# Order of the gate's values and the queries, key moves in two DMAs, and eight slots for x, in an encoder layer on eight cores

## The diff under test

It puts the second half of the gate's values behind the eight query tiles instead of ahead of them, with their weights, and with them the column sums of the spatial weights, the statistics, the reciprocal root (now inside the first attention steps) and the normalization; the spatial products move to later steps. A new column order lets each key or query piece be moved in 2 DMAs instead of 3 or 4. x gets eight slots instead of four, its issues stand between the key moves two by two, and the first six weight tiles are issued between the pieces of the first block. The order of the buffers `Pb` changes, so that the one in the query piece's space is the last of the 12. Left out of the diff: the renamed slot index of ScalarE's copy of a piece, and the calls that go by `SPATIAL`.

```diff
         mixG = uT
-        XS = [V(Z4 + i * 4096, F32, 1024) for i in range(4)]
+        XS = [V(o, F32, 1024) for o in [Z4 + i * 4096 for i in range(4)] + [Z5 + i * 4096 for i in range(4)]]
...
         ZH = [Z1 + 4104 * j + 2736 for j in range(8)]
-        Pb = [V(o, BF16, 2, NB) for o in [ZT + i * 1368 for i in range(6)] + [ZS + 4104] + ZH[0:5]]
+        Pb = [V(o, BF16, 2, NB) for o in [ZT + i * 1368 for i in range(6)] + ZH[0:5] + [ZS + 4104]]
...
             return h[:, j, 0:1024].rearrange("p (a b) -> p a b", a=2)
-        WK, WV, WKR, WQ, WO, WFF = 0, 6, 14, 32, 40, 88
+        WK, WV, WKR, WQ, WO, WFF = 0, 6, 14, 28, 40, 88
         wsrc = [wk_d[t] for t in range(2, 8)]
         wsrc += [wv_d[a, u] for a in range(2) for u in range(4)]
         wsrc += [wk_d[t] for t in range(2)]
-        for a in range(2):
-            wsrc += [wu_d[t] for t in range(4 * a, 4 * a + 4)] + [wgv_d[a, u] for u in range(4)]
-        wsrc += [wq_d[t] for t in range(8)]
+        wsrc += [wu_d[t] for t in range(4)] + [wgv_d[0, u] for u in range(4)] + [wu_d[t] for t in range(4, 8)]
+        wsrc += [wq_d[t] for t in range(8)] + [wgv_d[1, u] for u in range(4)]
...
             return side[a:] if n == 31 else side[a:a + 1 + (n + 1) % 2]
-        def rope_pieces(dst, src, which, c, x0, n):
-            d0 = 64 * c + 48 + 8 * which
+        def placed(dst, src, r0, c, x0, n):
+            d0 = 64 * c + r0
             return dst[d0:d0 + 8, :, x0:x0 + n], src[64 * c:64 * c + 64, 0:n]
-        def rest_pieces(j):
-            out = []
-            for ch in range(16):
-                a0, a1 = max(128 * j, 48 * ch), min(128 * j + 128, 48 * ch + 48)
-                if a0 < a1:
-                    out.append((64 * (ch % 2) + a0 - 48 * ch, ch // 2, a0 - 128 * j, a1 - a0))
-            return out
...
         assert ring_bank["sub", 22] == 0
+        SPATIAL = {24: 0, 8 * 32 + 8: 15}
+        SPATIAL.update({32 * u + 8 + 16 * i: 2 * u - 1 + i for u in range(1, 8) for i in range(2)})
+        SPATIAL_HALO = 8 * 32 + 20
...
             pe.wait_ge(*d_x.at(("halo_x", 1)))
-            for half in range(2):
-                for t in range(4 * half, 4 * half + 4):
-                    if t >= 2:
-                        pe.wait_ge(*d_g.at(("u", t - 2)))
-                    else:
-                        pe.wait_ge(*d_x.at(("cos", 3 - t)))
-                    own_tile((16, 24)[half] + t % 4, t, "u")
-                if half == 1:
-                    pe.wait_ge(*d_g.at(("u", 7)))
-                    pe.wait_ge(*c_in["wsT"].at(0))
-                    for i in range(2):
-                        mm(ps[:, 4 + i, :], onesb, wsTb[:, 4 * i:4 * i + 4, :].rearrange("p a b -> p (a b)"), True, True).then_inc(
-                            *pe_g.mark(("wsum", i)))
-                w = (20, 28)[half]
+            def gate_rows(t):
+                if t >= 2:
+                    pe.wait_ge(*d_g.at(("u", t - 2)))
+                else:
+                    pe.wait_ge(*d_x.at(("cos", 3 - t)))
+                own_tile((16, 24)[t // 4] + t % 4, t, "u")
+            def gate_values(half):
+                w = (20, 36)[half]
...
                     m.then_inc(*pe_g.mark(("v", n)))
+                    if n == 9:
+                        pe.wait_ge(*d_g.at(("q", 7)))
+                        pe.wait_ge(*c_in["wsT"].at(0))
+                        for i in range(2):
+                            mm(ps[:, 4 + i, :], onesb, wsTb[:, 4 * i:4 * i + 4, :].rearrange("p a b -> p (a b)"), True, True).then_inc(
+                                *pe_g.mark(("wsum", i)))
                 for sx in range(4):
                     used(w + sx, pe_g, ("v", 9 * half + 8))
+            for t in range(4):
+                gate_rows(t)
+            gate_values(0)
+            for t in range(4, 8):
+                gate_rows(t)
             for t in range(8):
-                if t == 0:
-                    pe.wait_ge(*d_g.at(("u", 6)))
-                elif t == 1:
-                    pe.wait_ge(*d_g.at(("bias", 7)))
+                if t < 2:
+                    pe.wait_ge(*d_g.at(("u", 6 + t)))
...
                 own_tile(WQ + t, t, "q")
+            gate_values(1)
...
                 elif kt == 0:
-                    pe.wait_ge(*d_g.at(("q", 7)))
+                    pe.wait_ge(*d_g.at(("bias", 7)))
...
                 value_side(n)
-            for half in range(2):
-                for t in range(4 * half, 4 * half + 4):
-                    ac.wait_ge(*d_g.at(("u", t)))
-                    act(uT[:, t, 0:NT], ut[t % 2][:, 0:NT], AF.Gelu).then_inc(*a_g.mark(("u", t)))
+            def gate_values(half):
...
                         *a_g.mark(("v", n)))
-            ac.wait_ge(*d_g.at("mr"))
-            act(mr, mr, AF.Ln).then_inc(*a_g.mark("mr_ln"))
-            ac.wait_ge(*a_g.at("mr_ln"))
-            act(mr, mr, AF.Exp, scale=-0.5).then_inc(*a_g.mark("mr"))
+            def gate_rows(t):
+                ac.wait_ge(*d_g.at(("u", t)))
+                act(uT[:, t, 0:NT], ut[t % 2][:, 0:NT], AF.Gelu).then_inc(*a_g.mark(("u", t)))
+            for t in range(4):
+                gate_rows(t)
+            gate_values(0)
+            for t in range(4, 8):
+                gate_rows(t)
             ac.wait_ge(*d_g.at(("rot", 2, 1)))
             for c in range(2):
-                dst, src = rope_pieces(qT, KS[1], 1, c, 0, NT)
+                dst, src = placed(qT, KS[1], 56, c, 0, NT)
                 ac.dma_start(out=dst, in_=src).then_inc(*ks_out[1].mark(("q", 1) if c else None, 16))
+            gate_values(1)
+            def gate_rstd():
+                ac.wait_ge(*d_g.at("mr"))
+                act(mr, mr, AF.Ln).then_inc(*a_g.mark("mr_ln"))
+                ac.wait_ge(*a_g.at("mr_ln"))
+                act(mr, mr, AF.Exp, scale=-0.5).then_inc(*a_g.mark("mr"))
...
                     ac.wait_ge(*pe_o.at(("sum", (k - NP) // 8)))
-                elif s == 12:
+                elif s == 22:
                     ac.wait_ge(*ks_out[1].at(("q", 7)))
                     ac.wait_ge(*ks_out[2].at(("q", 5)))
                 act(Pb[k % NP][:, s % 2, :], ps[:, ring_bank["e", s], 0:NB], AF.Exp, scale=0.125).then_inc(*a_e.mark(s))
+                if s == 7:
+                    gate_rstd()
...
                 tt(KB[i], RT[3], RT[1], ALU.add).then_inc(*d_x.mark(("rope", blk, 1)))
-            for half in range(2):
-                for t in range(4 * half, 4 * half + 4):
-                    b = TB[t % 2][0]
-                    ve.wait_ge(*pe_g.at(("u", t)))
-                    if t >= 2:
-                        ve.wait_ge(*a_g.at(("u", t - 2)))
-                    tt(b3(ut[t % 2]), ps[:, b:b + 3, 0:NB], b3(rown), ALU.mult).then_inc(*d_g.mark(("u", t)))
+            def gate_rows(t):
+                b = TB[t % 2][0]
+                ve.wait_ge(*pe_g.at(("u", t)))
+                if t >= 2:
+                    ve.wait_ge(*a_g.at(("u", t - 2)))
+                tt(b3(ut[t % 2]), ps[:, b:b + 3, 0:NB], b3(rown), ALU.mult).then_inc(*d_g.mark(("u", t)))
+            def gate_stats(n):
+                half, t = n // 9, n % 9
+                ve.wait_ge(*a_g.at(("v", n)))
+                ve.bn_stats(out=bnst[:, t, half, :], in_=gel[:, t, half * 512:(half + 1) * 512]).then_inc(*d_g.mark(("stats", n)))
                 if half == 1:
-                    ve.wait_ge(*c_in["lncols"].at(0))
-                    ve.wait_ge(*c_in["bias"].at(0))
-                    for hh in range(8):
-                        if hh % 4 == 0:
-                            ve.wait_ge(*pe_g.at(("wsum", hh // 4)))
-                        stt(biash[:, hh, :], ps[:, 4 + hh // 4, hh % 4 * 128:hh % 4 * 128 + 128], lncols[:, 1, hh:hh + 1], biash[:, hh, :],
-                            ALU.mult, ALU.add).then_inc(*d_g.mark(("bias", hh)))
-                for t in range(9):
-                    n = 9 * half + t
-                    ve.wait_ge(*a_g.at(("v", n)))
-                    ve.bn_stats(out=bnst[:, t, half, :], in_=gel[:, t, half * 512:(half + 1) * 512]).then_inc(*d_g.mark(("stats", n)))
-                    if half == 1:
-                        ve.wait_ge(*d_g.at(("stats", n)))
-                        ve.bn_aggr(out=bnmv[:, t, :], in_=bnst[:, t, :, :].rearrange("p a b -> p (a b)")).then_inc(*d_g.mark(("mean", t)))
-            ve.wait_ge(*d_g.at(("mean", 8)))
-            ts(mr, bnmv[:, :, 1], EPS, ALU.add).then_inc(*d_g.mark("mr"))
+                    ve.wait_ge(*d_g.at(("stats", n)))
+                    ve.bn_aggr(out=bnmv[:, t, :], in_=bnst[:, t, :, :].rearrange("p a b -> p (a b)")).then_inc(*d_g.mark(("mean", t)))
+            for t in range(4):
+                gate_rows(t)
+            for n in range(9):
+                gate_stats(n)
+            for t in range(4, 8):
+                gate_rows(t)
...
                     ve.wait_ge(*pe_s.at(32 * (u - 1) - 1))
-                if b == 0:
-                    for t in (0, 1, 2 + 3 * hh // 4, min(7, 2 + (96 * hh + 95) // 128)):
```

(111 more changed lines are left out.)

## What the kernel has to compute

```python
a = rms_norm(h, g_mix[i])
z = a @ w_in[i]                      # 2048 -> 5120: q, k, v, gu, gv
q = apply_partial_rope(q, cos, sin)  # first 16 of each 64 dims of 8 heads x 2 components
k = apply_partial_rope(k, cos, sin)
attn_out = diff_attention(q, k, v, lam, lambda_init, g_subln[i])
#   s = softmax(q k^T * scale); a = s[0] - lam * s[1]; o = rms_norm(a @ v)

def spatial_gating(u, v, ln_g, ln_b, w_s, b_s):
    u = gelu(u)
    v = layer_norm(gelu(v), ln_g, ln_b)
    vc = v.reshape(B, S // 128, 128, 8, 128)
    mixed = einsum('hpq,bcqhd->bcphd', w_s, vc) + b_s.T[None, None, :, :, None]
    return u * mixed.reshape(B, S, 1024)

mix = concatenate([attn_out, gmlp_out], axis=-1)
h = h + mix @ w_out[i]
```

## The kernel as it stood

| | |
|---|---|
| time, median of 3 runs | 1928.81 us (1928.18 to 1929.55) |
| the profiled execution's own time | 1930.37 us |
| its span, slowest core (core 2) | 1928.8 us; the cores 1919.9 to 1928.8 |
| TensorE busy | 1868.1 us, 97% |
| VectorE busy | 979.6 us, 51% |
| ScalarE busy | 770.9 us, 40% |
| GpSimd busy | 222.7 us, 12% |
| chain that ended last | TensorE 95%, DMA 2%, VectorE 1% |

### Its profile

The page is one execution under the profiler, slowest core; times in us unless marked ns, Lnnn a source line. Parts: engine busy times, 40 slices in busy tenths (PEclk is TensorE's granted clock), DMA queues, the critical chain, the costliest instruction groups (busy, mean ns, idle before and its releaser), DMA issues.

```text
span 1928.8 us, 34070 instructions; the slowest of 8 cores (1919.9 to 1928.8 us)
## 1 busy us (share of the span) xinstructions
PE 1868.1 (97%) x11850; PEld 1092.2 (57%) x11906; DVE 979.6 (51%) x1339; ACT 770.9 (40%) x1454; POOL 222.7 (12%) x326
## 2 busy tenths in 40 slices
PE   4999999998999999999999999999999999999996
PEld 1444455564556666666666545666644666644555
DVE  2654232244765555546666422666622466634568
ACT  4623201107999999853222100222200222233665
POOL 4510000000000000110000000000000000001232
PEclk9999999999999999999999999999999999999998
DMA  9772163282005455574444445444444464444613
GB/s 222 222 160 44 15 116 54 46 142 63 31 13 102 96 102 100 99 144 73 77 77 76 72 74 86 75 75 75 71 81 75 78 109 77 69 77 82 113 46 131
DMA packets 64034, 170.68 MB, mean 88 GB/s; under 512 B 10240, under 2 KB 24960, under 8 KB 63744
## 3 DMA queue, kind: packets, MB, share of 16 engines
q0 software_dynamic: 35136, 125.65, 39.6%
q1 hardware_dynamic: 27440, 41.55, 6.9%
q10 hardware_dynamic: 1296, 1.31, 0.2%
HBM read 279.42 MB, written 8.39 MB: 149 GB/s over the span
## 4 chain that ended last, share of the span: by engine, by line
PE 95%; DMA 2%; DVE 1%; issue 1%; ACT 0%; POOL 0%; SPq 0%; DVEq 0%; ACTq 0%; POOLq 0%
PE ps L400 95%; DMA big<-xo 1%; DVE big L1127 1%; ACT big L845 0%; DMA big<-big 0%; POOL big L1651 0%; DVE big L1130 0%; SPq L1760 0%; DVE big L1136 0%; SPq L1702 0%; ACT L845 0%; POOL big L1642 0%; DVEq L1818 0%; SPq L1695 0%; DVEq L1586 0%
## 5 line engine op out<-in xcount | busy, mean ns | idle before, releaser
L400 PE MATMUL ps<-big 128*128 128x342 bf16 (+4 forms) x11850 | 1868.1, 324 | 50.6 <-ACT big L845 15.0
L400 PEld LDWEIGHTS ps<-big 128*128 128x128 bf16 (+1 forms) x11906 | 1092.2, 98 | 825.9 <-issue 98.5
L845 ACT ACTIVATE big<-big 128x1024 f32<-128x1024 f32 (+11 forms) x550 | 414.2, 779 | 867.3 <-DVE big L1127 682.8
L1127 DVE TENSOR_TENSOR big<-big 128x342 f32<-128x342 f32 (+10 forms) x402 | 283.8, 717 | 167.5 <-ACT big L845 142.4
L1130 DVE SCALAR_TENSOR_TENSOR big<-big 128x1024 f32<-128x1024 f32 (+3 forms) x252 | 272.0, 1080 | 150.3 <-ACT big L845 137.8
L845 ACT ACTIVATE big<-ps 128x342 bf16<-128x342 f32 (+1 forms) x816 | 311.0, 517 | 66.8 <-PE ps L400 56.4
L1127 DVE TENSOR_TENSOR big<-ps,big 128x1026 f32<-128x1026 f32 (+6 forms) x247 | 202.2, 837 | 251.0 <-PE ps L400 241.9
L1127 DVE TENSOR_TENSOR big<-big,ps 128x342 f32<-128x342 f32 (+1 forms) x96 | 82.9, 866 | 272.7 <-PE ps L400 272.7
L845 ACT ACTIVATE big<-ps,big 128x512 bf16<-128x512 f32 (+1 forms) x74 | 47.3, 641 | 161.1 <-PE ps L400 161.1
L1642 POOL DMA_DIRECT2D big<-wup x88 | 46.5, 528 | 543.5 <-PE ps L400 509.3
L1642 POOL DMA_DIRECT2D big<-wo x48 | 25.4, 529 | 412.1 <-PE ps L400 396.5
(11 more groups left out here) (26 smaller groups left out, 74.5 us busy)
## 6 DMA issues: line engine op xcount, KB each, us to landing
big<-wup POOLq DMA_DIRECT2D x88, 512.0 KB, 5.1
big<-wo POOLq DMA_DIRECT2D x48, 512.0 KB, 6.4
big<-wdn POOLq DMA_DIRECT2D x32, 480.0 KB, 5.0
big<-xa SPq DMA_DIRECT2D x24, 512.0 KB, 5.0
big<-xo SPq DMA_DIRECT2D x16, 512.0 KB, 10.4
big<-wg POOLq DMA_DIRECT2D x16, 512.0 KB, 13.1
big<-wdn POOLq DMA_DIRECT2D x16, 448.0 KB, 4.7
y<-big SPq DMA_DIRECT2D x32, 192.0 KB, 2.0
```

Source lines behind the costliest of these rows:

```text
L400: return pe.matmul(out, lhsT=lhsT, rhs=rhs, start=start, stop=stop)
L845: return ac.activation(out=out, in_=in_, func=func, **kw)
L1127: return ve.tensor_tensor(out=out, in0=a, in1=b, op=op)
```

## Timing with the edit

The edit cost 2.8% of the run time.

The changed kernel took 1983.49 us (median of 4 runs, 1983.05 to 1985.17), the kernel before 1928.55: a ratio of 1.0285, 95% interval 1.0273 to 1.0298. It is 55 us slower; the forecast was 8 us faster. The spans of the eight cores went from 1919.9 to 1928.8 us up to 1972.7 to 1982.1.

The account below looks back on a forecast made before the run. TensorE, busy 97% of the span, was taken as the bound, so only its idle stretches could give time. Start, gate and attention entry summed to 9.2 us, one held back: 1920.5 us, range 1915.0 to 1925.5.

Parts of the forecast that it names:

- The start: First two key blocks: x first and weights spread, with 11.5 MB in by about 51.5 us; 4 us won.
- The first tile: First key tile at the start: 4.7 MB suffice, so it comes near 24 us instead of about 34.
- The term of 4 us: Gain at the start: 4 us, not 10, since the second key block waits for the DMA until about 52.
- The gate and the entry into attention: Gate's 1.88 us VectorE wait goes; entry into attention takes 7.4 us instead of 10.7; together 5.2 us won.
- The way to end slower: Second key block: x queue delays weights; function switch and late values cost more than query stall: 1934 us; slower 0.06.

## Looking back

### Why the prediction was wrong

The main cause of the 55 us: the change puts x's DMA issues behind the key moves in the sync engine's program. A move waits for VectorE to bring a key tile out of PSUM; VectorE adds the squares of a piece of x ahead of the next key tile; and that piece is issued only behind the move before. Each block of keys after the first then gets x two pieces at a time, one round of 9 to 10 us after another, while TensorE waits, the DMA is far from full (14 GB/s from 48 to 60 us, 126 from 60 to 80) and slots of x lie empty. With the issues put ahead of the moves and the two waits on key tiles taken away, and all else of the change kept, the kernel took 0.9979 of the time before (interval 0.9968 to 0.9990); with the issue order, the eight slots and the later weights put alone into the old kernel, cores 4 to 7 took 1985.1 us against 1924.2.

Point by point:

- *The start, forecast 4 us won.* Measured 60 us lost on the slowest core: the gate's rows began at 322.4 us instead of 262.4. The step that failed was that the 11.5 MB of the first two blocks arrive as fast as the DMA can move them, by about 52 us. That holds only if the DMAs are issued in time: the last two of these pieces were issued only at 69.4 us, and the last was scaled by 78.6. The forecast summed bytes over a rate and did not ask, for each issue, which wait stands ahead of it in its engine's program. The diff showed it: two pieces behind four of the six `move_keys` of a block, each of which waits for VectorE before it issues anything.
- *The first tile, forecast near 24 us instead of 34.* Right in kind: 98 matmuls by 48 us against 75 before, and the first block's keys done near 50 us. But the tile ended near 29 us, 5 us earlier than before and not 10. The bytes came as forecast, ScalarE having scaled its half of the eighth piece by 24.4 us; GpSimd, which scales the other half, scaled pieces and issued weights without a break from 14.2 to 28.8 us, and from 12 to 31 us TensorE waited 8.6 us for it. The forecast had no term for this. What was won was lost at the next block. On the slowest core:

```profile
19.56 4.79 ACT L846 ACTIVATE big<-big 128x512 bf16<-128x512 f32 x6 [0.61 <-DMA big<-xo]
...
24.62 4.17 POOL L1675 TENSOR_SCALAR big<-big 128x512 bf16<-128x512 f32 x2
```

- *The term of 4 us, with the issues put in order.* With x's issues ahead of the moves and the waits on key tiles gone, the gate on core 4 began at 257.7 us against 259.5 before, and on cores 4 to 7 at 260.3 on average against 261.2, across two chips: 1 to 2 us rather than 4. The DMA was full to 60 us, as the forecast assumed. TensorE on core 4 waited 2.5 us for the later weights; that this is the missing part was not tried. In all, the change with the issues in order won 4.2 us on cores 4 to 7 (1920.0 against 1924.2), half of the 8 that were forecast.
- *The gate and the entry into attention, forecast 5.2 us won.* Right on the slowest core: from the gate's first row tile to the thirteenth exponential it took 187.4 us before and 181.8 after, 5.6 less. But the stall that was read there, 5.37 us, was the largest of the eight; on four cores it was 1.9 to 2.0, and there the stretch gained some 2 us, so the forecast size holds for that core and not for the chip. A stall read on the slowest core is the upper end, not what each core gives back.
- *The way to end slower, forecast at 1934 us.* It named the weights as what would starve TensorE. They cost 0.35 us in the second part of the first block; the starvation came from x itself, and cost ten times as much as forecast.
- *The clock.* The forecast had no term for it. From 46 to 160 us TensorE made 245 matmuls at a mean granted clock of 0.72, where the kernel before made 430 in the 96 us from 32 on at 1.00. Of the 60 us, 44 are waits more than before (49 after 46.6 us, less 5 saved ahead of it, summed from the timeline); of the other 16, about 12 are matmuls that ran slower between the waits (65.6 us busy for those 245, where the rate before gives 245 x 93.8/430 = 53.5), and 4 are not accounted for. With x's issues ahead of the moves the clock on core 4 stayed at 1.00 to 180 us, so this part follows from the waits. The changed kernel, then the kernel before (after the length of the stretch come TensorE's busy time and matmuls; its clock is third from the end):

```profile
46.00:160.00 114.00, 65.62 (x245) 25.60 (x243) 39.73 (x51) 41.92 (x59) 36.79 (x23) 0.72 0.38 118
...
32.00:128.00 96.00, 93.84 (x430) 44.52 (x439) 51.46 (x67) 48.81 (x70) 45.49 (x34) 1.00 0.81 217
```

Which of the two order changes matters more is settled by the two halves: with the waits on the first key tiles alone taken away the kernel still took 1.0190 of the time before; with the moves alone put behind the issues, 0.9993. The waits are worth some 12 to 18 us while the moves stand ahead (across two chips), and 7 us once they do not (1926.7 against 1920.0 on cores 4 to 7).

### What to carry to other kernels

A load's arrival is set by its issue, and its issue by every wait ahead of it in the program of the engine that issues it; more slots buy nothing when the issue stands behind a wait for work that itself needs the load. Before summing bytes over a rate, follow each issue back: what must have finished, and does that chain lead through the data being loaded? Put prefetches ahead of stores and moves that depend on compute; whether another engine's queue would do as well was not tried here.

### What was not expected of the hardware

The idle time cost more than itself. From 60 to 80 us, with 15 matmuls in 20 us, the granted clock was 0.50, that is 1.2 GHz; in the filled stretch behind it, from 80 to 100 us, it was 0.92, with 89 matmuls, where the kernel with x's issues ahead of the moves made 94 to 98 in such a stretch at 1.00 (core 4). A table load and the last GELU between the values and the exponentials cost only 2.12 us of TensorE's time, the same on all eight cores in the four traced kernels that had the new order of gate and queries.
